# A hybrid transformer in one kernel: the modulation products moved from the attention stage into the MLP, unsplit, in four column groups

## The chip, the cores and the metric

The kernel runs on one core of one Trainium2 chip, as one launch. The metric is the device time in microseconds (us); lower is better. Before the change the median of three runs was 2794.55 us.

## The reference, cut to what matters

All is float32. A first block of two layers mixes dilated attention and an mLSTM, then an MLP; a second block of two mixers (MLA, gated linear attention) is modulated by a condition. What the change concerns is the condition's path: it depends on the inputs alone and is first read after the MLP of layer 1.

```
# first_block, for l in range(2), x is [512, 1024]
h = rms_norm(x, norm_mix_w[l]);  z = h @ w_in[l] + b_in[l]
ya = dilated_mixture_attention(aq, ak, av)          # 8 heads of 64
qk = silu(causal_short_conv(z[..., mq, mk]))        # mLSTM, 4 heads of 128
hm = mlstm_chunkwise(mq, mk, mv, mi, mf)
x = x + (sigmoid(ga) * (ya @ w_proj_att) + sigmoid(gb) * (yb @ w_proj_mlstm)) @ w_out[l]
x = x + square(relu(rms_norm(x, norm_mlp_w[l]) @ w_ff1[l])) @ w_ff2[l]     # 1024 -> 4096 -> 1024

def modulation(cond, w, bias):                      # w is [1024, 3072]
    m = silu(cond) @ w + bias
    return split(m, 3)                              # shift, scale, gate

# second_block, for i in range(2)
sx, scx, gx = modulation(c, ada_w[i], ada_b[i])     # for the tokens
sc, scc, gc = modulation(c_ctx, ada_w[i], ada_b[i]) # for the context
hx = rms_norm(x, norm_g[i]) * (1 + scx) + sx        # and hc with sc, scc
x = x + gx * yx                                     # after the mixer
```

## The kernel before, in words

Five programs, one for each engine, are written out in order by hand; semaphores join them. Nothing is scheduled afterwards: an engine works in the order in which its program was written and waits where it is told to.

**Weights.** All big products use a split: a float32 matrix is a rounded part `hi` (fp32r) and the rest `lo`, and a product is three matmuls, hi·hi, lo·hi, hi·lo (L699 to L701). Weights come in units of 1 MB, [128, 4, 512], in the order of one plan. SP loads unit i into one of two stages (`sp_weights`, L653) once unit i-2 is split. ScalarE makes `hi` (`act_split`, L663) when TensorE is done with unit i-2, VectorE makes `lo` (`dve_split`, L672). Both are one unit ahead of TensorE. A unit against 512 tokens is 48 matmuls of 512 columns, four steps of 12.

**Weaving.** A stage of an engine is a generator that yields after each step. `run((a, 3), (b, 2))` takes three steps of a, two of b, and so on; when one ends, the other runs alone. All of PE (TensorE), ACT (ScalarE) and DVE (VectorE) weave the same stages in the same proportion.

**The attention stage of a layer.** 32 rounds (four blocks of 128 queries times eight heads), with 128 to 512 keys. Each has three steps that overlap with the neighbouring rounds: scores of round s (L1137), transposes of the probabilities of s-1 (L1146), values of s-2 (L1156). Between them stand the minimum on VectorE (L1187), the exponential on ScalarE (L1232) and copies on both. After eight heads the output is turned (L1164). Beside it, 3:2, runs the filler: 32 product steps of the mLSTM's inputs (with the convolution on ScalarE, GpSimd and VectorE), the gates' product, then the modulation and the mLSTM's gates, woven 2:1:

```
def pe_filler(self, q, l):
    yield from self.pe_mlstm_inputs(q, l)
    yield from woven((self.pe_modulation(q, l), 2), (self.pe_mlstm_gates(q, l), 1))
```

**The modulation** (L1370 to L1460). Six groups of 512 columns, two units each. The two conditions, hi and lo, are four stationary columns, and a unit is eight matmuls of 512 columns into four rows (L1382, L1383). ScalarE copies the rows, GpSimd's queue loads the bias as a fifth row, and TensorE sums and turns them: four small matmuls for shift and scale (L1395), one of 512 columns for the gates (L1397). VectorE copies the result; the gate rows go to DRAM. The units stand in the plan behind the mLSTM's inputs, so that they go through both splits.

**The MLP of a layer** (L1797 to L1854). Five turns. Turn c widens into hidden chunk c (`f1`: two times two units, PSUM banks 0 to 3, then ReLU and square) and narrows chunk c-1 (`f2`: two times two units, banks 4 to 7, added to x). TensorE goes from unit to unit; nothing stands between.

**GpSimd's queue** issues the small loads (bias rows, the context) and the mLSTM's work in program order.

Of the kernel before, what the change touches and what calls it, by code (L numbers as in the profile page):

```python
# [7 lines left out]
P = 128  # L8
# [10 lines left out]
DEPTH = 2  # L19
# [29 lines left out]
def constants():  # L49
# [150 lines left out]
class Signals:  # L200


    def __init__(self, nc, ctx):
# [17 lines left out]
        self.bias_load = landed("bias_load", 2)  # L221
        self.ada_row_load = landed("ada_row_load", 2)
# [64 lines left out]
        self.cond_hi = done("cond_hi")  # L287
        self.cond_lo = done("cond_lo")
# [76 lines left out]
class Layout:  # L365
# [37 lines left out]
    def kept_tiles(self):  # L403
        place = self.place
        self.end = self.at = 229344 - 2048
        self.slab = [place("row_slab0", [P, P])]
        self.mod_gain = [place(f"mod_gain{i}", [P, 2, 8]) for i in range(DEPTH)]
        self.mod_shift = [place(f"mod_shift{i}", [P, 2, 8]) for i in range(DEPTH)]
        self.cond = place("silu_cond", [P, KT, 2])
        self.cond_split = place("silu_cond_split", [P, KT, 4], F32R)  # L410
        self.mod_cols = place("mod_cols", [P, 2, 16])
        self.rope_work = place("rope_work", [P, 6, XT, 8])
        self.pos_i = place("positions", [P, XT], I32)
        self.pos_f = place("positions_f", [P, XT])
        self.at = self.base + 2 * DM * 4
        self.slab += [place(f"row_slab{i}", [P, P]) for i in (1, 2)]

    def layer_tiles(self):
# [47 lines left out]
        self.mlp_junk = place("mlp_junk", [P, DM])  # L466
        self.mlp_diag = place("mlp_diag", [P, XT, P])
        mlp_end = self.at
# [101 lines left out]
class Kernel(Layout):  # L570
# [19 lines left out]
    def layer_plan(self, l):  # L590
# [5 lines left out]
        for g in range(6):  # L596
            plan += units(f"ada{l}.{g}", self.ins["ada_w_2"][l], 512 * g)
# [772 lines left out]
    def pe_modulation(self, q, i):  # L1370
        S, both = self.S, self.cond_split
        sel = self.cst[0:5, C_SEL2:C_SEL2 + 2]
        for g in range(6):
            b, b2, r = g % 2, 1 - g % 2, self.tok[(9 + g) % 2]
            for u in range(2):
                n, kn, hi, lo = self.weights(f"ada{i}.{g}.{u}")
                q.wait_ge(S.w_lo, n)
                q.wait_ge(S.cond_lo, i)
                if u == 0:
                    self.pe_bank(q, b)  # L1380
                for k in range(4):
                    q.e.matmul(self.ps[0:4, b, :], both[:, 4 * u + k, :], hi[:, k, :], start=(u == 0 and k == 0), stop=False)  # L1382
                    last = q.e.matmul(self.ps[0:4, b, :], both[:, 4 * u + k, :], lo[:, k, :], start=False, stop=(u == 1 and k == 3))  # L1383
                last.then_inc(*S.product.of(("ada", i, g, u)))
                S.product.also(("unit", n))
                yield
            self.full[b] = [(S.mod_copied, (i, g))]
            yield
            q.wait_ge(S.mod_copied, (i, g))
            q.wait_ge(S.ada_row_load, (i, g))  # L1390
            q.wait_ge(S.setup_load, "constants")
            self.pe_bank(q, b2)
            if g < 4:
                for m in range(4):
                    last = q.e.matmul(self.ps[:, b2, 2 * m:2 * m + 2], r[0:5, m * P:(m + 1) * P], sel, start=True, stop=True)  # L1395
            else:
                last = q.e.matmul(self.ps[0:2, b2, :], sel, r[0:5, :], start=True, stop=True)  # L1397
            last.then_inc(*S.mod_turned.of((i, g)))
            self.full[b2] = [(S.mod_columns, (i, g))]

    def act_modulation(self, q, i):
        S, cond, both = self.S, self.cond, self.cond_split
        if i:
            q.wait_ge(S.cond_lo, i - 1)
        q.e.activation(cond[:, :, :], self.cols[:, COND:COND + 16].rearrange("p (c k) -> p k c", c=2), ACT.Silu).then_inc(*S.act.of())
        q.wait_ge(S.act, LAST)
        q.e.activation(both[:, :, 0:2], cond[:, :, :], ACT.Copy).then_inc(*S.cond_hi.of(i))
        for g in range(6):
            for u in range(2):
                self.act_split(q)  # L1410
                yield
            r = self.tok[(9 + g) % 2]
            q.wait_ge(S.product, ("ada", i, g, 1))
            self.mod_row_free(q, i, g)
            q.e.activation(r[0:4, :], self.ps[0:4, g % 2, :], ACT.Copy).then_inc(*S.mod_copied.of((i, g)))
            yield

    def mod_row_free(self, q, l, g):

        S = self.S  # L1420
        if g == 0:
            q.wait_ge(S.qk_turned, (l, "ak", 3))
        elif g == 1:
            q.wait_ge(S.if_turned, l)
        else:
            q.wait_ge(S.mod_turned, (l, g - 2))

    def dve_modulation(self, q, i):
        S, both, mod, gain, shift = self.S, self.cond_split, self.mod_cols, self.mod_gain[i], self.mod_shift[i]
        q.wait_ge(S.cond_hi, i)  # L1430
        q.e.tensor_tensor(both[:, :, 2:4], self.cond[:, :, :], both[:, :, 0:2].bitcast(F32), ALU.subtract).then_inc(*S.cond_lo.of(i))
        for g in range(6):
            b2, r = 1 - g % 2, self.tok[(9 + g) % 2]
            for u in range(2):
                self.dve_split(q)
                yield
            yield
            q.wait_ge(S.mod_turned, (i, g))
            if g < 4:
                q.e.tensor_copy(mod[:, :, 4 * g:4 * g + 4], self.ps[:, b2, 0:8].rearrange("p (m c) -> p c m", m=4)).then_inc(*S.mod_columns.of((i, g)))  # L1440
            else:
                q.e.tensor_copy(r[0:2, :], self.ps[0:2, b2, :]).then_inc(*S.mod_columns.of((i, g)))
        ng = self.cols[:, NORM_G + 8 * i:NORM_G + 8 * i + 8]
        q.wait_ge(S.mod_columns, (i, 3))
        q.e.tensor_copy(shift[:, :, :], mod[:, :, 0:8])
        q.e.tensor_scalar(gain[:, :, :], mod[:, :, 8:16], 1.0, None, ALU.add).then_inc(*S.dve.of())
        q.wait_ge(S.dve, LAST)
        q.e.tensor_tensor(gain[:, :, :], gain[:, :, :], ng.unsqueeze(1).broadcast_to([P, 2, 8]), ALU.mult).then_inc(*S.dve.of())

    def pool_modulation(self, q, i):  # L1450

        S = self.S
        for g in range(6):
            r = self.tok[(9 + g) % 2]
            self.mod_row_free(q, i, g)
            q.e.dma_start(r[4:5, :], self.ins["ada_b_2"][i, 512 * g:512 * g + 512].unsqueeze(0)).then_inc(*S.ada_row_load.of((i, g)))
            if g >= 4:
                q.wait_ge(S.mod_columns, (i, g))
                q.e.dma_start(self.gate_rows[i][:, (g - 4) * 512:(g - 3) * 512], r[0:2, :]).then_inc(*S.gate_store.of((i, g)))

# [65 lines left out]
    def pe_filler(self, q, l):  # L1526
        yield from self.pe_mlstm_inputs(q, l)
        yield from woven((self.pe_modulation(q, l), 2), (self.pe_mlstm_gates(q, l), 1))

    def act_filler(self, q, l):  # L1530
        yield from self.act_mlstm_inputs(q, l)
        self.act_mqk_silu(q, l)
        yield from woven((self.act_modulation(q, l), 2), (self.act_mlstm_gates(q, l), 1))

    def dve_filler(self, q, l):
        yield from self.dve_mlstm_inputs(q, l)
        yield from woven((self.dve_modulation(q, l), 2), (self.dve_mlstm_gates(q, l), 1))
# [5 lines left out]
    def pool_mlstm(self, q, l):  # L1543
# [4 lines left out]
        q.wait_ge(S.gate_store, (l, 5))  # L1548
# [70 lines left out]
    def dve_mlstm(self, q, l):  # L1619
        S, rs, den = self.S, self.tiny[:, 100:100 + XT * MH], self.tiny[:, 96:98]  # L1620
        q.wait_ge(S.gate_store, (l, 5))
        q.wait_ge(S.gate_store, (l, 4))
# [175 lines left out]
    def pe_mlp(self, q, l):  # L1798
        S = self.S
        run((self.pe_norm(q, ("mlp", l), self.x_tiles(), KT, self.mlp_diag, range(8)), 1))  # L1800
        for c in range(5):
# [3 lines left out]
            for g in range(2 * (c > 0)):  # L1805
                run((self.pe_tokens(q, ("f2", l, c - 1, g), self.halves(f"f2.{l}.{c - 1}.{g}"), [(self.up[(c - 1) % 2], t) for t in range(XT)], 512,
                                    self.SIDE, lambda t, c=c, g=g: [(S.added, (l, c - 1, g, t))],
                                    lambda k, j, c=c: q.wait_ge(S.hidden_lo, (l, 8 * (c - 1) + 7))), 1))

    def act_mlp(self, q, l):  # L1810
        S = self.S
        gain = self.cols[:, NORM_MLP + 8 * l:NORM_MLP + 8 * l + 8]
        run((self.act_norm(q, ("mlp", l), self.hx, XT, KT, gain, range(8)), 1))
        for c in range(5):
# [13 lines left out]
            for g in range(2 * (c > 0)):  # L1828
                for end, t in self.act_units(q, self.halves(f"f2.{l}.{c - 1}.{g}"), XT):
                    if end and c == 4 and g == 1:  # L1830
                        self.act_square(q, self.after_mlp(l), t, self.x[:, t, :], self.mlp_junk, (S.added, (l, 3, 1, t)))

    def dve_mlp(self, q, l):
# [3 lines left out]
        for c in range(5):  # L1837
# [11 lines left out]
            for g in range(2 * (c > 0)):  # L1849
                for end, t in self.dve_units(q, self.halves(f"f2.{l}.{c - 1}.{g}"), XT):  # L1850
                    if end:
                        part = self.x[:, t, g * 512:(g + 1) * 512]
                        q.wait_ge(*self.made(("f2", l, c - 1, g), t))
                        q.e.tensor_tensor(part, self.ps[:, 4 + t, :], part, ALU.add).then_inc(*S.added.of((l, c - 1, g, t)))  # L1854

# [1075 lines left out]
    def pool_program(self, q):  # L2931
        self.pool_setup(q)
        for l in range(DEPTH):
# [3 lines left out]
            self.pool_mlstm_inputs(q, l)  # L2937
            self.pool_modulation(q, l)
            self.pool_mlstm(q, l)
        self.pool_context(q)  # L2940
# [152 lines left out]
```

## Time and profile before

| | us | |
|---|---|---|
| three runs | 2787.89, 2794.55, 2801.84 | median 2794.55 |
| the profiled execution | 2796.22 | its span 2794.4, granted clock 0.955 |
| TensorE busy | 2586.9 | 93% of the span |
| VectorE, ScalarE, GpSimd busy | 1318.8, 1042.5, 149.4 | 47%, 37%, 5% |
| transfers | 202.11 MB | mean 72 GB/s |
| last chain | | 79% TensorE, 8% VectorE, 8% ScalarE |
| the modulation's loads | 24 of 1024 KB | 5.1 to landing, on SP's queue |

In the rows further down, each begins with a start and a duration in us, or with a line of the program; `L1382` is line 1382 of the kernel before. A matmul in float32 (not fp32r) shows as two instructions. A busy time of TensorE holds the latency of each matmul (0.39 us for 512 columns), more than the distance to the next. "idle" in square brackets is the time in which the engine stood still before the row, and what ended it.

### The profile page before, as it was taken

To read this page: it belongs to the slowest core of one execution; us is meant where nothing else is said; L and a number is where in the kernel's file an instruction comes from. 1 tells how busy PE (TensorE), PEld (TensorE's weight loads), DVE (VectorE), ACT (ScalarE), POOL (GpSimd) and SP (SyncE) were. 2 spreads that over 40 slices of the span, in tenths; PEclk is the share of its full clock that TensorE was granted. 3 is DMA by queue.
4 is the path that set the end of the run, shared out by engine and by line. 5 is a ranking of instruction groups with operands and counts; after the bars stand their busy time and mean duration, and the time that the engine had idled before them with its cause. 6 is when DMAs were issued, how large, how long until landed. Compare 5 with 4: busy or idle time off the path is not lost.

```text
span 2794.4 us, 31267 instructions
## 1 busy us (share of the span) xinstructions
PE 2586.9 (93%) x12647; PEld 2091.6 (75%) x12647; DVE 1318.8 (47%) x2512; ACT 1042.5 (37%) x1647; POOL 149.4 (5%) x199
## 2 busy tenths in 40 slices
PE   7997899899999999799989999899999999898887
PEld 6774477788888776357878888788888987687675
DVE  4444556444433443455544434333666664432574
ACT  3324423242331332443333223233555552542562
POOL 1220100000000031010000000000000000001320
PEclk9997899999999999789999999999999999899988
DMA  4223312222322221331233232211000001121001
GB/s 146 80 77 97 125 61 82 85 91 91 102 95 93 84 92 54 121 110 62 77 105 97 93 104 91 80 51 40 17 17 23 31 8 41 54 76 60 31 8 46
DMA packets 103470, 202.11 MB, mean 72 GB/s; under 512 B 7513, under 2 KB 10344, under 8 KB 103200
## 3 DMA queue, kind: packets, MB, share of 16 engines
q1 hardware_dynamic: 100192, 193.09, 21.3%
q0 software_dynamic: 3136, 7.04, 0.9%
q8 instruction: 100, 1.64, 0.2%
q14 instruction: 42, 0.34, 0.0%
HBM read 198.00 MB, written 2.11 MB: 72 GB/s over the span
## 4 chain that ended last, share of the span: by engine, by line
PE 79%; DVE 8%; ACT 8%; issue 3%; POOL 1%; DMA 0%; SPq 0%; DVEq 0%; ACTq 0%; POOLq 0%
PE ps L699 20%; PE ps L701 20%; PE ps L700 20%; PE ps L2209 3%; ACT w_hi L663 2%; PE ps L794 2%; PE ps L2193 2%; DVE w_lo L672 2%; PE ps L1137 1%; PE ps L1382 1%; PE ps L1383 1%; PE ps L2690 1%; PE ps L2370 1%; PE ps L2079 1%; PE ps L1156 1%
## 5 line engine op out<-in xcount | busy, mean ns | idle before, releaser
L672 DVE TENSOR_TENSOR w_lo<-w_stage,w_hi 128x2048 fp32r<-128x2048 f32 (+4 forms) x188 | 412.7, 2196 | 652.3 <-ACT w_hi L663 652.2
L663 ACT ACTIVATE w_hi<-w_stage 128x2048 fp32r<-128x2048 f32 (+4 forms) x188 | 343.2, 1827 | 655.8 <-PE ps L701 647.0
L699 PE MATMUL ps<-hx_hi,w_hi 128*128 128x512 f32 (+2 forms) x984 | 396.0, 402 | 2.7 <-DVE w_lo L672 2.7
L700 PE MATMUL ps<-hx_lo,w_hi 128*128 128x512 f32 (+2 forms) x984 | 385.8, 392 | 0.0
L701 PE MATMUL ps<-hx_hi,w_lo 128*128 128x512 f32 (+2 forms) x984 | 385.6, 392 | 0.0
L699 PE MATMUL ps<-w_hi,hx_hi 128*128 128x512 f32 (+1 forms) x576 | 230.9, 401 | 0.0
L701 PE MATMUL ps<-w_hi,hx_lo 128*128 128x512 f32 (+1 forms) x576 | 223.7, 388 | 0.0
L700 PE MATMUL ps<-w_lo,hx_hi 128*128 128x512 f32 (+1 forms) x576 | 223.7, 388 | 0.0
L699 PEld LDWEIGHTS ps<-hx_hi,w_hi 128*128 128x128 f32 (+2 forms) x984 | 184.1, 187 | 50.9 <-issue 8.1
L701 PEld LDWEIGHTS ps<-hx_hi,w_lo 128*128 128x128 f32 (+2 forms) x984 | 183.9, 187 | 42.0
L700 PEld LDWEIGHTS ps<-hx_lo,w_hi 128*128 128x128 f32 (+2 forms) x984 | 184.3, 187 | 41.1 <-issue 1.4
L699 PE MATMUL ps<-w_hi,hidden_hi 128*128 128x512 f32 x512 | 199.2, 389 | 0.0
L700 PE MATMUL ps<-w_lo,hidden_hi 128*128 128x512 f32 x512 | 199.2, 389 | 0.0
L701 PE MATMUL ps<-w_hi,hidden_lo 128*128 128x512 f32 x512 | 199.2, 389 | 0.0
L1232 ACT ACTIVATE prob<-prob,tiny 128x128 f32<-128x128 f32 (+3 forms) x64 | 35.9, 562 | 251.3 <-DVE tiny L1187 251.3
L701 PEld LDWEIGHTS ps<-w_hi,hx_lo 128*128 128x128 f32 x576 | 110.1, 191 | 23.0
L700 PEld LDWEIGHTS ps<-w_lo,hx_hi 128*128 128x128 f32 x576 | 110.3, 192 | 20.9
L699 PEld LDWEIGHTS ps<-w_hi,hx_hi 128*128 128x128 f32 x576 | 110.3, 192 | 20.6
L2209 PE MATMUL ps<-mla_v,mla_probT 128*128 128x64 f32 x896 | 111.0, 270 | 0.3
L700 PEld LDWEIGHTS ps<-w_lo,hidden_hi 128*128 128x128 f32 x512 | 96.1, 188 | 20.0
L699 PEld LDWEIGHTS ps<-w_hi,hidden_hi 128*128 128x128 f32 x512 | 96.1, 188 | 19.9
L701 PEld LDWEIGHTS ps<-w_hi,hidden_lo 128*128 128x128 f32 x512 | 96.1, 188 | 19.9
(445 smaller groups left out, 4448.3 us busy)
## 6 DMA issues: line engine op xcount, KB each, us to landing
w_stage<-in_w_ff SPq DMA_DIRECT2D x64, 1024.0 KB, 5.2
w_stage<-in_w_in SPq DMA_DIRECT2D x44, 1024.0 KB, 5.0
w_stage<-in_ada_w SPq DMA_DIRECT2D x24, 1024.0 KB, 5.1
w_stage<-in_gla_w_in SPq DMA_DIRECT2D x12, 1024.0 KB, 5.1
w_stage<-in_w_out SPq DMA_DIRECT2D x8, 1024.0 KB, 5.1
w_stage<-in_mla_w_in SPq DMA_DIRECT2D x6, 1024.0 KB, 5.1
w_stage<-in_w_proj_att SPq DMA_DIRECT2D x4, 1024.0 KB, 5.1
w_stage<-in_w_proj_mlstm SPq DMA_DIRECT2D x4, 1024.0 KB, 5.1
```

What stands on the lines that cost most here:

```text
L663: q.e.activation(hi, self.staged(i), ACT.Copy).then_inc(*S.w_hi.of(i))
L672: q.e.tensor_tensor(lo, self.staged(i), hi.bitcast(F32), ALU.subtract).then_inc(*S.w_lo.of(i))
L699: e.matmul(out, a[0], b[0], start=start, stop=False)
L700: e.matmul(out, a[0], b[1], start=False, stop=False)
L701: return e.matmul(out, a[1], b[0], start=False, stop=stop)
L794: last = q.e.matmul(self.ps[:, b, j * P:(j + 1) * P], tiles[lo + j][:, k * P:(k + 1) * P], diag[:, lo + j, :], start=True, stop=True)
L1137: q.e.matmul(self.ps[:, b, 0:n], self.qT[hp:hp + AHD, h // 2, i * P:(i + 1) * P], self.kT[hp:hp + AHD, h // 2, 0:n], start=True, stop=True ...
L1156: last = q.e.matmul(self.ps[:, 7, 0:AHD], self.probT[u % 2][:, j * P:(j + 1) * P], self.av[:, j, h * AHD:(h + 1) * AHD], start=(j == 0), s ...
L1232: q.e.activation(p, p, ACT.Exp, bias=self.tiny[:, 64 + h:65 + h], scale=-1.0, accum_out=self.tiny[:, 72 + h:73 + h]).then_inc(*S.att_exp.o ...
L1382: q.e.matmul(self.ps[0:4, b, :], both[:, 4 * u + k, :], hi[:, k, :], start=(u == 0 and k == 0), stop=False)
L2193: last = q.e.transpose(s[:, j * P:(j + 1) * P], p[:, j * P:(j + 1) * P], self.ident)
L2209: last = q.e.matmul(self.ps[:, b, 0:LV], p[:, j * P:(j + 1) * P], self.mla_v[:, k0 // P + j, h, :], start=(j == 0), stop=(j == n // P - 1))
```

## The change

The modulation's units leave the plan, and with it the splits and SP's queue. GpSimd's queue loads them, unsplit, into one stage of their own (`ada_stage`, 1 MB). The modulation leaves the attention stage; its steps are called in the MLP, one behind each of the sixteen `f2` units (n = 0 to 15): a unit of the modulation for n < 12, and for even n from 2 to 12 the turn of the group before. The stationary operand is the condition for one of four rows of weights k, padded with zeros to 32 columns; the four matmuls of a unit write to four groups of 32 rows of one PSUM bank, at column positions 0, 32, 64, 96 of the array. The selecting columns of the turn now sum five rows: one from each group and the bias in row 2. Attention is woven 3:1 with what is left beside it, on all three engines. `ada_row` lies over the MLP's junk tile, so the square of x at the end of the MLP waits for the gate rows' stores.

```diff
 def constants():
-        c[[r, 2 + r, 4], C_SEL2 + r] = 1.0
+        c[[r, 32 + r, 64 + r, 96 + r, 2], C_SEL2 + r] = 1.0
...
 def layer_plan(self, l):
-        for g in range(6):
-            plan += units(f"ada{l}.{g}", self.ins["ada_w_2"][l], 512 * g)
...
 def pe_filler(self, q, l):
         yield from self.pe_mlstm_inputs(q, l)
-        yield from woven((self.pe_modulation(q, l), 2), (self.pe_mlstm_gates(q, l), 1))
+        yield from self.pe_mlstm_gates(q, l)
...
 def pe_mlp(self, q, l):
+                for n, _ in enumerate(product):
+                    if n % XT == XT - 1:
+                        self.pe_modulation(q, l, 4 * (c - 1) + 2 * g + n // XT)
...
+    def pe_modulation(self, q, l, n):
+        if n and n % 2 == 0 and n <= 12:
+            g = n // 2 - 1
+            b, r, sel = 2 + g % 2, self.ada_row[g % 2], self.cst[:, C_SEL2:C_SEL2 + 2]
+            q.wait_ge(S.mod_copied, (l, g))
+            q.wait_ge(S.ada_row_load, (l, g))
...
+        if n < 12:
+            g, half = n // 2, n % 2
+            q.wait_ge(S.ada_load, (l, n))
+            q.wait_ge(S.cond, l)
+            if half == 0:
+                self.pe_bank(q, g % 2)
+            for k in range(4):
+                last = q.e.matmul(self.ps[32 * k:32 * k + 32, g % 2, :], self.cond[:, 4 * half + k, :], self.ada_stage[:, k, :],
+                                  start=(half == 0), stop=(half == 1), tile_position=(0, 32 * k))
+            last.then_inc(*S.mod_product.of((l, n)))
...
+    def act_modulation(self, q, l, n):
+        if n < 12 and n % 2:
+            q.wait_ge(S.mod_product, (l, n))
+            self.mod_row_free(q, l, g)
+            q.e.activation(self.ada_row[g % 2][:, :], self.ps[:, g % 2, :], ACT.Copy).then_inc(*S.mod_copied.of((l, g)))
...
+    def pool_modulation(self, q, l):
+        q.wait_ge(S.normed, (("mlp", l), KT - 1, 0))
+        q.e.memset(self.cond[:, :, :], 0.0).then_inc(*S.cond_zeroed.of(l))
+        w = self.ins["ada_w_2"][l].rearrange("(k p) n -> p k n", p=P)
+        for g in range(6):
+            for half in range(2):
+                if 2 * g + half:
+                    q.wait_ge(S.mod_product, (l, 2 * g + half - 1))
+                q.e.dma_start(self.ada_stage[:, :, :], w[:, 4 * half:4 * half + 4, 512 * g:512 * g + 512]).then_inc(...)
+            r = self.ada_row[g % 2]
+            q.wait_ge(S.mod_copied, (l, g))
+            q.e.dma_start(r[2:3, :], self.ins["ada_b_2"][l, 512 * g:512 * g + 512].unsqueeze(0)).then_inc(...)
...
 def pe_program(self, q):            # the same on ACT and DVE
-            run((self.pe_attention(q, l), 3), (self.pe_filler(q, l), 2))
+            run((self.pe_attention(q, l), 3), (self.pe_filler(q, l), 1))
```

On ScalarE, in layer 0, the mLSTM's SiLU comes with half of the attention still to do. `prob` is the softmax's exponential, `w_hi` a weight split, `gates` the mLSTM's gates, `token_tile` (L1415) the copy of modulation rows. Before:

```order
L1366 ACTIVATE mlstm_qk<-mlstm_qk 128x2048 x2
L1405 ACTIVATE silu_cond<-feature_columns 128x16
L1407 ACTIVATE silu_cond_split<-silu_cond 128x8x2
L663 ACTIVATE w_hi<-w_stage_54 128x2048
L663 ACTIVATE w_hi<-w_stage_55 128x2048
L1232 ACT_TABLE_LOAD
L1232 ACTIVATE prob_94,tiny<-prob_94,tiny 128x384
L1241 ACTIVATE probT_95<-ps 128x384
L1466 ACTIVATE gates<-gates 128x16
L1468 ACTIVATE gates<-gates 128x16
L1470 ACT_TABLE_LOAD
L1470 ACTIVATE gates<-gates 128x16
```

With the change, the same place on ScalarE: the last softmax round (512 keys), then the copy of the input/forget gates, SiLU and gates.

```order
L1234 ACTIVATE prob_92,tiny<-prob_92,tiny 128x512
L1243 ACTIVATE probT_93<-ps 128x512
L1250 ACTIVATE y_att_hi<-ps 128x4x128
L665 ACTIVATE w_hi<-w_stage_55 128x2048
L1288 ACTIVATE token_tile_88<-ps 8x512
L1368 ACT_TABLE_LOAD
L1368 ACTIVATE mlstm_qk<-mlstm_qk 128x2048 x2
L1375 ACTIVATE gates<-gates 128x16
L1377 ACT_TABLE_LOAD
L1377 ACTIVATE gates<-gates 128x16
L1379 ACT_TABLE_LOAD
L1379 ACTIVATE gates<-gates 128x16
```

The gates' chain no longer stands among softmax rounds; it follows the last of them, with none beside it.

On TensorE, in the MLP of layer 0, the border of two `f2` units (`w0`, `w1` are the two weight buffers, `hidden0` the chunk that is narrowed). Before:

```order
L700 MATMUL ps<-w0_lo_57,hidden0_hi_112 128x512
L701 MATMUL ps<-w0_hi_56,hidden0_lo_113 128x512
L699 MATMUL ps<-w1_hi_58,hidden0_hi_112 128x512
L700 MATMUL ps<-w1_lo_59,hidden0_hi_112 128x512
L701 MATMUL ps<-w1_hi_58,hidden0_lo_113 128x512
```

With the change, such a border behind the third `f2` unit (n = 2):

```order
L702 MATMUL ps<-w1_lo_59,hidden0_hi_110 128x512
L703 MATMUL ps<-w1_hi_58,hidden0_lo_111 128x512
L1786 MATMUL ps<-constant_columns_49,ada_row0_121 128x2 x4
L1798 MATMUL ps<-ada_stage_123,silu_cond_120 32x512 x4
L701 MATMUL ps<-w0_hi_56,hidden0_hi_110 128x512
L702 MATMUL ps<-w0_lo_57,hidden0_hi_110 128x512
```

Four small matmuls of the turn and the four of the unit now stand between two units of the MLP.

## Rows read from the trace of the kernel before

**Rows 1.** Busy time by stretch: two halves of attention, layer 1's attention, an MLP.
```profile
core 0: us, PE busy (x) PEld busy (x) DVE busy (x) ACT busy (x) POOL busy (x), PEclk, DMA share, GB/s
102.10:221.00 118.90, 111.93 (x504) 86.41 (x504) 51.03 (x110) 37.48 (x70) 29.70 (x20) 0.97 0.21 67
221.00:333.40 112.40, 88.59 (x376) 44.74 (x374) 54.30 (x103) 52.04 (x69) 3.49 (x7) 0.80 0.38 122
996.40:1228.00 231.60, 200.81 (x878) 131.41 (x878) 105.33 (x213) 89.63 (x140) 33.19 (x27) 0.89 0.29 94
577.00:915.00 338.00, 335.61 (x1481) 277.67 (x1479) 136.54 (x128) 100.97 (x103) 0.42 (x4) 1.00 0.30 97
```

**Rows 2.** TensorE in order of time, first half (start, duration, idle before).
```profile
115.86 0.48 PE L1137 MATMUL ps<-att_kT,att_qT 64*128 64x128 f32 x2
...
122.22 0.49 PE L1137 MATMUL ps<-att_kT,att_qT 64*128 64x128 f32 x2
...
154.29 0.70 PE L1137 MATMUL ps<-att_kT,att_qT 64*128 64x256 f32 x2
...
169.16 0.70 PE L1137 MATMUL ps<-att_kT,att_qT 64*128 64x256 f32 x2
...
176.08 0.70 PE L1137 MATMUL ps<-att_kT,att_qT 64*128 64x256 f32 x2
...
198.44 0.39 PE L700 MATMUL ps<-w_lo,hx_hi 128*128 128x512 f32 x1
...
203.24 0.39 PE L700 MATMUL ps<-w_lo,hx_hi 128*128 128x512 f32 x1
```

**Rows 3.** All engines in order of time, layer 0, 225 to 270.
```profile
227.49 0.41 PE L1268 MATMUL ps<-constant_columns,token_tile 8*128 8x8 f32 x4 [0.68 <-ACT token_tile L1286]
...
231.40 3.71 ACT L1366 ACTIVATE mlstm_qk<-mlstm_qk 128x2048 f32<-128x2048 f32 x2
...
242.31 0.91 PE L1137 MATMUL ps<-att_kT,att_qT 64*128 64x384 f32 x2
...
243.54 0.78 PE L1156 MATMUL ps<-att_v,probT 128*128 128x64 f32 x6
...
245.69 1.28 ACT L1470 ACT_TABLE_LOAD   x1
...
247.45 0.56 DVE L1485 TENSOR_TENSOR gates<-gates 128x4 f32<-128x4 f32 x3
...
248.06 0.61 PE L1506 MATMUL ps<-gates,constant_columns 128*128 128x16 f32 x2 [3.75 <-DVE gates L1485]
...
249.03 1.65 PE L1137 MATMUL ps<-att_kT,att_qT 64*128 64x384 f32 x2
...
258.19 0.67 PE L1513 MATMUL ps<-constant_columns,gates 128*4 128x128 f32 x4
...
266.87 1.20 DVE L1495 TENSOR_TENSOR_SCAN running_max_row<-ps,zero_row 4x512 f32<-4x512 f32 x1
```

**Rows 4.** TensorE in order of time, second half of the attention.
```profile
283.51 1.05 PE L1395 MATMUL ps<-constant_columns,token_tile 5*128 5x2 f32 x8 [1.30 <-ACT token_tile L1415]
...
322.61 1.02 PE L1397 MATMUL ps<-token_tile,constant_columns 5*2 5x512 f32 x2
323.56 1.12 PE L1137 MATMUL ps<-att_kT,att_qT 64*128 64x512 f32 x2
...
326.12 1.12 PE L1137 MATMUL ps<-att_kT,att_qT 64*128 64x512 f32 x2
```

**Rows 5.** Longest wait in the MLP (us, times, longest); a group's weight loads.
```profile
ACT w_hi L663 <- PE ps L701: 196.4, 23, 9.0
...
L699 PEld LDWEIGHTS ps<-w_hi,hidden_hi 128*128 128x128 f32 x512 | 96.1, 188 | 19.9
```

**Rows 6.** Transfers: queue, count, KB each, median us to landing.
```profile
w_stage<-in_w_ff SPq DMA_DIRECT2D x64, 1024.0 KB, 5.2
...
context_residual<-in_ctx POOLq DMA_DIRECT2D x1, 1024.0 KB, 5.4
```

More of the change, by code:

```diff
@@ L466, in layer_tiles @@
         self.mlp_junk = place("mlp_junk", [P, DM])
+        diag_at = (self.at + 31) // 32 * 32
         self.mlp_diag = place("mlp_diag", [P, XT, P])
+        self.cond = self.view("silu_cond", [P, KT, 32], diag_at)
+        self.ada_row = [self.view(f"ada_row{i}", [P, 512], diag_at - 4096 + 2048 * i) for i in range(2)]
+        self.ada_stage = place("ada_stage", [P, 4, 512])
         mlp_end = self.at
@@ L1366, in act_mqk_silu @@
             q.e.activation(self.mqk[:, 4 * part:4 * part + 4, :], self.mqk[:, 4 * part:4 * part + 4, :], ACT.Silu).then_inc(*S.mqk.of((l, part)))
[L1370 to L1448, printed above, removed]
@@ L1805, in pe_mlp @@
             for g in range(2 * (c > 0)):
[L1806 to L1808 removed]
+                product = self.pe_tokens(q, ("f2", l, c - 1, g), self.halves(f"f2.{l}.{c - 1}.{g}"), [(self.up[(c - 1) % 2], t) for t in range(XT)], 512,
+                                         self.SIDE, lambda t, c=c, g=g: [(S.added, (l, c - 1, g, t))],
+                                         lambda k, j, c=c: q.wait_ge(S.hidden_lo, (l, 8 * (c - 1) + 7)))
+                for n, _ in enumerate(product):
+                    if n % XT == XT - 1:
+                        self.pe_modulation(q, l, 4 * (c - 1) + 2 * g + n // XT)
     def act_mlp(self, q, l):
@@ L1854, in dve_mlp @@
                         q.e.tensor_tensor(part, self.ps[:, 4 + t, :], part, ALU.add).then_inc(*S.added.of((l, c - 1, g, t)))
+                    if t == XT - 1:
+                        self.dve_modulation(q, l, 4 * (c - 1) + 2 * g + end)
+    def pe_modulation(self, q, l, n):
+        S = self.S
+        if n and n % 2 == 0 and n <= 12:
[3 more added lines that the diff above has]
+            q.wait_ge(S.ada_row_load, (l, g))
+            self.pe_bank(q, b)
+            if g < 4:
+                for m in range(4):
+                    last = q.e.matmul(self.ps[:, b, 2 * m:2 * m + 2], r[:, m * P:(m + 1) * P], sel, start=True, stop=True)
+            else:
+                last = q.e.matmul(self.ps[0:2, b, :], sel, r[:, :], start=True, stop=True)
+            last.then_inc(*S.mod_turned.of((l, g)))
+            self.full[b] = [(S.mod_columns, (l, g))]
+        if n < 12:
[8 more added lines that the diff above has]
+            last.then_inc(*S.mod_product.of((l, n)))
+            if half:
+                self.full[g % 2] = [(S.mod_copied, (l, g))]
```

71 lines of the change are left out of this document (49 added, 22 removed).

## The prediction

> **What bounds the kernel now.** I read the split into stretches first [rows 1], then TensorE in order of time inside the attention stage [rows 2, 3], then the waits of the MLP [rows 5] and the transfers [rows 6]. The reader is to see two regimes. In the MLP, TensorE is busy 335.61 of 338.00 us at a granted clock of 1.00 [rows 1]: whatever is put between its products there is paid in full. The attention stage falls into two halves. In the first (102.10 to 221.00) TensorE is busy 111.93 of 118.90 us at 0.97, because each round of attention has two product steps beside it. By 221 these products are used up, with half of the 32 heads' rounds still to do. In the second half (221.00 to 333.40) the modulation stands beside them: TensorE is busy 88.59 of 112.40 us at a mean clock of 0.80, so some of it runs at the lower of the two levels, 1.2 GHz in place of 2.4. The cause is seen at 248.06: TensorE waited 3.75 us for the gates, and the next scores took 1.65 us where they took 0.91 before [rows 3]. ScalarE and VectorE also split twelve modulation units per layer there, in line with the softmax. Layer 1 repeats it: 996.40 to 1228.00 is 231.60 us, against 231.30 us from 102.10 to 333.40.
>
> **The attention stage, with the modulation out and the weave 3:1.** 96 steps of attention, three to a round, give 32 rounds. The products beside them are 16 (mlstm q and k), 8 (v) and 8 (output gate), also 32, so each round now has one. Then attention is over, and the input/forget gates follow alone.
> - Products: a matmul of 512 columns goes every 0.2286 us (198.44 to 203.24 is 21 of them [rows 2]), a step of 12 takes 2.743 us, 32 steps 87.8 us.
> - Attention's own part of a round: with 128 keys 6.36 us from 115.86 to 122.22, less two steps (5.49), 0.87; with 256 keys 6.92 (169.16 to 176.08) less 5.49, 1.43; with 384 keys 242.31 to 244.32, the end of the values, 2.01 [rows 3]; with 512 keys 323.56 to 326.12, a round with nothing beside it, 2.56 [rows 4]. Eight rounds of each: 55.0 us.
> - The turn of the output after each eighth head: the first round that holds one lasts 14.87 us (154.29 to 169.16) against 6.92, so 7.95 more. I take 2.0 for each of the other three, 14.0 in all.
> - Not in these terms: the first 118.90 us hold 87.8 + 8 x 0.87 + 8 x 1.43 + 7.95 + 2.0 = 116.2, so 2.7 are unexplained (splits and convolution ahead of the softmax on ScalarE and VectorE). Over 32 rounds, 5.4.
> - The tail after attention, which before lay among the rounds and is now a serial chain: 24 gate matmuls, 5.5; the wait for ScalarE's copy, 0.7 (227.49); SiLU of q and k, a table load of 1.28 (as at 245.69) and 3.71; three short activations of 0.2 with two table loads, 3.2; VectorE's sums 0.8; TensorE 1.0 (248.06 to 249.03); VectorE 0.4; TensorE 0.7; the scan 1.2 [rows 3]; eight hand-offs of 0.1. Together 19.3. Nothing covers it on TensorE, and the product after it starts at the lower clock, as the one at 333 does now.
>
> A layer's stage comes to 87.8 + 55.0 + 14.0 + 5.4 + 19.3 = 181.5 us against 231.3 and 231.6, so 49.9 less, and 99.9 less for two layers. That the softmax chain still fits in one step: between the end of a round's scores and their transposes lie the values, one product step and the next scores, at 128 keys about 3.6 us, against min, exp and hand-offs of about 1 us, and up to 1.9 + 2.3 us of a split once in four rounds. Where that overlaps badly, 1 us is lost; it is in the 5.4 in part.
>
> **The modulation in the MLP.** Per layer twelve units, each after one of the narrowing units, on TensorE's path:
> - Four fp32 matmuls of 512 columns onto four groups of 32 columns. One fp32 matmul is two instructions, one after the other: at 322.61 two passes take 0.95 us to the next instruction [rows 4], 0.43 each when the break is taken off. No row shows two column groups at work, so the bounds: all four side by side, 0.86 us; all in a row, 3.44. TensorE starts its instructions in program order, and the two passes of one matmul need the same columns. If the next group's first pass can run beside the second pass of the one before, there are five slots, 2.15 us, which is also midway between the ends. I take that: 24 x 2.15 = 51.6 us (20.6 to 82.6).
> - Breaks: a matmul lasts 0.39 and the next starts after 0.23, so to run the array empty costs 0.16, and a weight load that nothing hides 0.19 [rows 2, 5]. Once per unit at the small end 0.2, on both sides 0.7. I take 0.5: 12.0 us (4.8 to 16.8).
> - Turning the rows: eight groups of four small matmuls at 1.05 (283.51) and four of the 512-column kind at 0.95 [rows 4], 12.2 us.
>
> The Trainium skill, "TensorEngine Tiling (Array Packing)", Key Properties, says that a change of the tiling mode, not only of the tile, drains TensorE. That speaks against the change, since 24 units switch there and back. No row here shows a change of mode; by that rule the break lies at its dear end, 16.8 us, and the sum would be 4.8 us later.
>
> Hidden: ScalarE waits 196.4 us in the MLP for products before it may split [rows 5], so the 0.6 us copies of the modulation, two SiLU table loads and VectorE's small copies have room; splits are one unit ahead. If that cover went, each copy would cost 0.6 us, 7 us in all. The 24 weight loads that leave SP's queue gain nothing, since SP was not late.
>
> The new wait is TensorE's for the modulation weights. There is one buffer, so a load starts when the unit before has been multiplied, and behind it on TensorE stands the next narrowing product. It has one unit of 48 matmuls, 10.9 us. A 1 MB load from the same queue landed in 5.4 us, and the weights' own take 5.2 [rows 6]. The two end to end take 10.6, and a load after an odd unit starts some 1.5 us later (copy and bias row first) but has 1 us of turning more. I cost this at nothing, with little to spare.
>
> **Sum.** -99.9 + 51.6 + 12.0 + 12.2 = -24.1 us. The profiled execution took 2796.2 us (span 2794.4 and 1.8 around it), so 2772.1; the median of the runs shown is 1.7 below it, so 2770 us.
>
> **Rivals.**
> 1. All four groups side by side. The Trainium skill, "TensorE: Matmul & The Clock Gate", Packing small matmuls, gives a packed group the time of one matmul and about 4 ns per further tile, and no row here bears on it. As a mechanism in rows: 0.86 per unit, 20.6 us for 24, sum -55.1, 2739 us. For it: different columns have nothing to wait for. Against it: passes start in order, and the second pass of each matmul needs the first to be through.
> 2. The groups run one after the other: 82.6 us, sum +6.9, 2801 us, no change that can be told. For it: every row shows TensorE with one matmul's columns in flow at a time. Against: no row has two free groups to show.
> 3. The loads come late (slower). Eighteen of the 24 loads have only one unit to land in. It decides from about 12.2 us after the product, where 18 waits of 1.3 us eat the 24.1. At 16 us each wait is 5 us, and like the one of 3.75 us at 248.06 it leaves TensorE at half speed for some 2.5 us more: 18 x 7.5 = 135 us, 2905 us. Against it: 5.4 us landing, DMA busy share 0.30 in the MLP [rows 1].
> 4. One product step is too little to hide the softmax chain, and the rounds don't shrink as the sum says. With 1.5 us of waiting in each of 64 rounds less the 5.4 per layer already counted, 85 us come back: 2855 us. Against it: chains of about 1 us before a 3.6 us slot. At a third of that, 2798 us.
>
> **How the numbers follow.** My forecast (five slots) 0.50, own range 2750 to 2792; rival 1 0.13; rival 2 0.26; rival 3 0.06; rival 4 0.05, mostly in its mild form. A measurement of this kernel tells about 0.5% from no change, 14 us, so faster means under 2780.6 and slower over 2808.5. Faster: 0.36 from the forecast, 0.13 from rival 1, 0.04 from the others, 0.53. Same: 0.13 + 0.17 from rival 2 + 0.02, 0.32. Slower: 0.01 + 0.05 + 0.06 + 0.03, 0.15. The range reaches from rival 1 with its dear breaks (2735) to rival 2 with dear breaks (2806), and leaves out the rest of these and the late loads.
>
> **What would show it.** From the first scores to the first spread of the mLSTM about 181 us in each layer, TensorE's clock near 1.0 up to the gates, then some 11 us idle. One product step between rounds; rounds of 3.6 to 5.3 us. In the MLP, the first to last instruction of a modulation unit about 2.2 us (0.9 or 3.5 by the first two rivals), the stretch about 38 us longer per layer, and no wait on the modulation's load. Wrong would be: a wait there, a clock under 1.0 in the MLP, or an attention stage over 195 us.

## The result, and the profile after

The median of four runs is 2721.84 us (2718.01 to 2727.15) against 2796.55 us for the kernel before beside it: a ratio of 0.9732 [0.9714, 0.975], faster by 75 us. The profiled execution took 2718.01 us (span 2716.2, granted clock 0.968), 78.2 less than the 2796.22 of before. The forecast was 2770 us, its range 2735 to 2806.

The page of the kernel after: busy time and instructions of TensorE and of both halves of the split.

```profile
PE 2531.7 (93%) x12647; PEld 2059.9 (76%) x12647; DVE 1265.0 (47%) x2486; ACT 1004.3 (37%) x1625; POOL 167.8 (6%) x225
...
L674 DVE TENSOR_TENSOR w_lo<-w_stage,w_hi 128x2048 fp32r<-128x2048 f32 (+4 forms) x164 | 358.1, 2184 | 552.0 <-ACT w_hi L665 551.9
L665 ACT ACTIVATE w_hi<-w_stage 128x2048 fp32r<-128x2048 f32 (+4 forms) x164 | 297.6, 1816 | 536.3 <-PE ps L703 536.3
```

The 24 modulation units are gone from both splits: 164 units are left of 188. The splits themselves were hardly what TensorE waited for: in the second half of layer 0's attention before, two waits for one came to 0.6 us. The time lies in the attention stage, here cut into first half, end of the first half, second half and tail (busy time and count by engine; then TensorE's granted clock, the DMA share and GB/s).

```profile
102.50:180.00 77.50, 72.37 (x329) 53.09 (x329) 38.61 (x98) 34.29 (x68) 27.08 (x17) 0.96 0.18 58
180.00:221.00 41.00, 39.99 (x198) 28.58 (x196) 19.58 (x47) 11.70 (x23) 0.55 (x1) 1.00 0.13 33
221.00:254.80 33.80, 32.76 (x172) 24.30 (x172) 11.68 (x37) 6.49 (x16) 0.00 (x0) 1.00 0.19 63
254.80:277.00 22.20, 11.16 (x52) 6.04 (x52) 6.10 (x12) 12.48 (x12) 1.07 (x2) 0.74 0.18 60
```

Against [rows 1]: from the first scores to the mLSTM's first spread it is 174.5 us (layer 1: 958.92 to 1133.59, 174.7) where it was 231.3 and 231.6. The whole of it up to 254.80 runs near full clock, where before the second half had 0.80. The next rows are TensorE in order of time: a round with 512 keys, a turn of the output, the gates behind attention, and in the MLP a modulation unit and a turn of its rows (start, duration, idle time before and its releaser).

```profile
224.23 1.12 PE L1139 MATMUL ps<-att_kT,att_qT 64*128 64x512 f32 x2
...
229.52 1.12 PE L1139 MATMUL ps<-att_kT,att_qT 64*128 64x512 f32 x2
...
137.11 1.09 PE L1166 MATMUL ps<-constant_columns,y_tok 128*128 128x128 f32 x4 [3.01 <-ACT probT L1243]
...
272.74 0.61 PE L1415 MATMUL ps<-gates,constant_columns 128*128 128x16 f32 x2 [8.58 <-DVE gates L1394]
...
277.01 1.20 PE L1468 MATMUL ps<-running_max_row,constant_columns 4*128 4x512 f32 x1
...
603.23 0.39 PE L703 MATMUL ps<-w_hi,hidden_lo 128*128 128x512 f32 x1
603.54 1.06 PE L1798 MATMUL ps<-ada_stage,silu_cond 128*32 128x512 f32 x8
604.54 0.50 PE L701 MATMUL ps<-w_hi,hidden_hi 128*128 128x512 f32 x1
...
627.44 0.39 PE L703 MATMUL ps<-w_hi,hidden_lo 128*128 128x512 f32 x1
...
627.67 0.95 PE L1786 MATMUL ps<-constant_columns,ada_row 128*128 128x2 f32 x8
...
628.54 0.64 PE L1798 MATMUL ps<-ada_stage,silu_cond 128*32 128x512 f32 x4
```

A unit with its eight passes (two to each fp32 matmul) holds TensorE from 603.54 to 604.54. From the last product to the next it is 1.31 us; a product alone is followed after 0.23, so the unit costs 1.08, breaks included. No idle time stands before it. How the passes lie is read by counting those alive in narrow stretches inside the unit (the columns are TensorE's busy time and passes, weight loads, GpSimd, clock, DMA).

```profile
603.50:603.60 0.10, 0.06 (x4) 0.06 (x8) 0.00 (x0) 1.00 0.00 0
603.60:603.80 0.20, 0.20 (x4) 0.10 (x8) 0.00 (x0) 1.00 0.00 0
603.80:604.00 0.20, 0.20 (x5) 0.00 (x0) 0.00 (x0) 1.00 0.00 0
604.00:604.20 0.20, 0.20 (x8) 0.00 (x0) 0.00 (x0) 1.00 0.00 0
604.20:604.40 0.20, 0.20 (x4) 0.00 (x0) 0.00 (x0) 1.00 0.00 0
```

Four passes are in flight from the first 0.1 us on; near 604.0 these end and the other four begin (eight seen in one stretch). All four groups work side by side, pass against pass. The Trainium skill, "TensorE: Matmul & The Clock Gate", Part 3 on packing small matmuls, gives a packed group the span of one matmul and some 4 ns per further tile. The trace agrees on the span, for fp32 with its two passes; the few ns are finer than these rows show.

### The profile page after: what moved, and what is told of

Its sections match the earlier page's. It is cut to its first block, busy times and chain, and to the rows that moved or that the text cites. A ratio compares the mean times of both kernels' runs of the same rounds, so it can differ in the third digit from the quotient of the medians.

```text
span 2716.2 us, 31188 instructions
## 1 busy us (share of the span) xinstructions
PE 2531.7 (93%) x12647; PEld 2059.9 (76%) x12647; DVE 1265.0 (47%) x2486; ACT 1004.3 (37%) x1625; POOL 167.8 (6%) x225
## 4 chain that ended last, share of the span: by engine, by line
PE 81%; DVE 8%; ACT 7%; issue 2%; POOL 1%; DMA 0%; SPq 0%; DVEq 0%; POOLq 0%; ACTq 0%
PE ps L701 21%; PE ps L703 21%; PE ps L702 21%; PE ps L2213 3%; PE ps L796 2%; PE ps L2197 2%; ACT w_hi L665 2%; PE ps L1139 1%; DVE w_lo L674 1%; PE ps L1158 1%; PE ps L1798 1%; PE ps L1148 1%; PE ps L2694 1%; PE ps L2374 1%; PE ps L2083 1%
## 5 line engine op out<-in xcount | busy, mean ns | idle before, releaser
L674 DVE TENSOR_TENSOR w_lo<-w_stage,w_hi 128x2048 fp32r<-128x2048 f32 (+4 forms) x164 | 358.1, 2184 | 552.0 <-ACT w_hi L665 551.9
L665 ACT ACTIVATE w_hi<-w_stage 128x2048 fp32r<-128x2048 f32 (+4 forms) x164 | 297.6, 1816 | 536.3 <-PE ps L703 536.3
L703 PEld LDWEIGHTS ps<-hx_hi,w_lo 128*128 128x128 f32 (+2 forms) x984 | 184.9, 188 | 42.5
L701 PEld LDWEIGHTS ps<-w_hi,hidden_hi 128*128 128x128 f32 x512 | 96.1, 188 | 37.7 <-issue 18.5
L701 PEld LDWEIGHTS ps<-w_hi,hx_hi 128*128 128x128 f32 x576 | 109.4, 190 | 19.6
L702 PEld LDWEIGHTS ps<-w_lo,hidden_hi 128*128 128x128 f32 x512 | 96.2, 188 | 19.4
L2213 PEld LDWEIGHTS ps<-mla_v,mla_probT 128*128 128x128 f32 x896 | 107.5, 192 | 0.9 <-ACT mla_probT L2234 0.9
```

Source lines behind the costliest of these rows:

```text
L665: q.e.activation(hi, self.staged(i), ACT.Copy).then_inc(*S.w_hi.of(i))
L674: q.e.tensor_tensor(lo, self.staged(i), hi.bitcast(F32), ALU.subtract).then_inc(*S.w_lo.of(i))
L701: e.matmul(out, a[0], b[0], start=start, stop=False)
L702: e.matmul(out, a[0], b[1], start=False, stop=False)
L703: return e.matmul(out, a[1], b[0], start=False, stop=stop)
L2213: last = q.e.matmul(self.ps[:, b, 0:LV], p[:, j * P:(j + 1) * P], self.mla_v[:, k0 // P + j, h, :], start=(j == 0), stop=(j == n // P - 1))
```

## The experiments

Each kernel was timed against the kernel before on the same chip; ratios are to that. In the recorded expectations e2 is the move alone, with the old weave. Edits are to the kernel after unless said.

**Control.** The kernel after, unaltered.

> The changed kernel once more, unaltered, as the base for the three beside it: 0.9732 of before, [0.9714, 0.975], so about 2722 us.

2719.74 us, ratio 0.9716 [0.9699, 0.9733].

### Which part of the change gives the gain?

**The weave alone.** The kernel before, with only its proportion changed; all three engines alike.

```diff
-            run((self.pe_attention(q, l), 3), (self.pe_filler(q, l), 2))
+            run((self.pe_attention(q, l), 3), (self.pe_filler(q, l), 1))
```

> The kernel before with nothing but the weave at 3:1: the modulation, split, then follows attention alone with the gates. Theory (moving the modulation gives the gain, the weave by itself little): the woven part ends at about 255 us as in the changed kernel, then 12 units bound by splits and loads at about 5 us each; a stage of 220 to 235 us against 231, 2775 to 2805 us in all. Rival (the weave is the gain): 50 us less than before, 2745.

2785.77 us, 0.9954 [0.9936, 0.9972]: 14 us. Its attention stage in two stretches, to the last round and after it:

```profile
102.00:255.00 153.00, 145.86 (x697) 106.83 (x696) 70.38 (x180) 53.05 (x108) 27.56 (x18) 0.98 0.17 52
255.00:328.80 73.80, 50.77 (x182) 20.09 (x180) 32.98 (x30) 39.06 (x33) 4.00 (x8) 0.79 0.53 171
```

The woven part is as short as in the kernel after (153.0 against 152.3). Then the last product steps, the modulation and the gates stand without attention for 73.8 us, with TensorE 23 us idle, and the stage takes 226.8. The time is as the theory had it; that the move by itself gives the gain, as it also says, the next run denies.

**The move alone.** The kernel after with the old proportion; all three engines alike.

```diff
-            run((self.pe_attention(q, l), 3), (self.pe_filler(q, l), 1))
+            run((self.pe_attention(q, l), 3), (self.pe_filler(q, l), 2))
```

> The change with the modulation moved, but attention woven 3:2 as before. Theory (the gain comes from taking the modulation out, and a round is bound by TensorE with or without products beside it): the first 16 rounds take 119 us as before, the other 16 rounds run alone at 2.0 and 2.56 us with the gates' chain among them, a stage of 165 to 170 us against 174.5, so 10 to 20 us less than the control, 2702 to 2712. Rival (the 3:1 weave is what gives the gain: rounds without products wait for the softmax chain): 16 rounds lose 1 us or more each per layer, 2740 us or more.

2782.82 us, 0.9944 [0.993, 0.9959]: 17 us. The stage lasts from 102.5 to 306.56, 204 us, not the 165 to 170 of my theory. Two halves and a piece of the second, then TensorE at the gates and in a round with 512 keys that has nothing beside it:

```profile
102.50:221.00 118.50, 112.21 (x503) 86.46 (x501) 51.02 (x110) 36.95 (x69) 29.17 (x19) 0.97 0.21 67
221.00:311.00 90.00, 76.17 (x253) 49.13 (x254) 26.46 (x82) 31.82 (x56) 0.54 (x1) 0.56 0.05 14
250.00:300.00 50.00, 49.62 (x153) 32.68 (x154) 16.25 (x54) 12.62 (x31) 0.00 (x0) 0.50 0.00 1
```

```profile
240.16 0.61 PE L1415 MATMUL ps<-gates,constant_columns 128*128 128x16 f32 x2 [9.29 <-DVE gates L1394]
...
276.97 2.07 PE L1139 MATMUL ps<-att_kT,att_qT 64*128 64x512 f32 x2
...
281.62 1.22 PE L1139 MATMUL ps<-att_kT,att_qT 64*128 64x512 f32 x1
```

With the 9.29 us wait the clock falls to the lower level, 1.2 GHz, and attention by itself does not bring it back: from 250 to 300 it is 0.50, though TensorE is busy 49.62 of the 50 us. The round takes 4.65 us where [rows 4], with nothing beside it but at full clock, have 2.56. In the kernel after, the same round with a whole product step (2.74 us) beside it takes 5.29: only 0.64 us more than the slow round without one. That is what the proportion buys, and a reading by durations at full clock can't see it.

So the weave alone gives 14 us, the move alone 17, both together 80 (control): some 49 us come only with both edits. With the weave alone the modulation is left without attention; with the move alone attention is left without products. Either way a stretch of low clock remains.

**A proportion between.** 5:2 instead of 3:1 on all three engines.

```diff
-            run((self.pe_attention(q, l), 3), (self.pe_filler(q, l), 1))
+            run((self.pe_attention(q, l), 5), (self.pe_filler(q, l), 2))
```

> The change with attention woven 5:2, so that the 38 steps beside it end with attention's 96 and the gates' chain no longer follows alone. Theory (the 22 us tail, some 12 of them idle on TensorE, is the cost that 3:1 leaves): about 10 us less per layer, 2700 us. Rival (steps out of phase with the rounds put transposes or values right behind what they wait for): no gain or a loss, 2722 to 2760.

2769.23 us, 0.9894 [0.9877, 0.991], 50 us slower than 3:1: the theory fell, and the loss is larger than the rival's. The stage by stretch, and two of the waits:

```profile
102.50:180.00 77.50, 66.29 (x263) 50.78 (x264) 30.67 (x78) 27.03 (x55) 20.07 (x12) 0.87 0.17 55
180.00:220.00 40.00, 36.81 (x169) 28.04 (x169) 17.66 (x40) 12.02 (x22) 6.69 (x5) 0.96 0.12 34
220.00:268.00 48.00, 46.99 (x226) 32.80 (x225) 18.46 (x47) 13.08 (x26) 1.08 (x2) 1.00 0.16 50
276.00:298.50 22.50, 12.64 (x50) 9.75 (x50) 4.77 (x18) 9.38 (x12) 0.00 (x0) 0.55 0.00 1
```

```profile
172.18 0.75 PE L1158 MATMUL ps<-att_v,probT 128*128 128x64 f32 x4 [3.06 <-DVE y_tok L1211]
...
283.51 0.61 PE L1415 MATMUL ps<-gates,constant_columns 128*128 128x16 f32 x2 [9.20 <-DVE gates L1394]
```

The stage lasts from 101.94 to 298.54, 196.6 us. Two things are seen. With five steps to two a product step falls at a changing place in the round, where 3:1 puts one step at the same place in every round; waits like the one at 172.18 appear, and the clock is 0.87 up to 180. And the gates' chain is not covered: TensorE still waits 9.20 us for it, and what is left of attention then runs without products at 0.55 from 276 on, as in the move alone, while the stretch before it (220 to 268) had 1.00. How the loss divides between the two was not measured.

**Is it the clock, and not the softmax chain?** The move alone (e2), with 26 steps of three needless 512-column matmuls into a free bank behind the gates' part.

```diff
         yield from self.pe_mlstm_gates(q, l)
+        self.pe_bank(q, 0)
+        for _ in range(26):
+            for _ in range(3):
+                q.e.matmul(self.ps[:, 0, :], self.hx.hi[:, 0, 0:P], self.hx.hi[:, 1, :], start=True, stop=True)
+            yield
```

> The 3:2 weave of e2 with 26 steps of three needless matmuls of 512 columns (into a free PSUM bank, never read) behind the gates, two steps in a round of attention. They add 78 matmuls of 0.23 us, 18 us per layer at full clock. Theory (e2 lost its second half to the lower clock, since attention alone does not bring it back): rounds of 512 keys take 2.56 + 1.4 = 4.0 us in place of 4.64, the granted clock returns to 1.00 there, and the kernel is up to 10 us per layer faster than e2 in spite of the added work, 2763 to 2783 us. Rival (the rounds are held up by the softmax chain, and the clock is only a sign of it): 10 to 18 us more per layer than e2, 2803 to 2819 us.

2782.57 us, 0.993 [0.9908, 0.9951], the same as without them (2782.82). The trace tells why:

```profile
246.00:262.00 16.00, 15.37 (x54) 10.73 (x55) 4.55 (x16) 2.72 (x8) 0.00 (x0) 0.61 0.00 1
262.00:306.00 44.00, 42.12 (x217) 28.62 (x216) 14.44 (x47) 13.84 (x28) 0.54 (x1) 1.00 0.01 4
```

```profile
278.64 1.12 PE L1139 MATMUL ps<-att_kT,att_qT 64*128 64x512 f32 x2
279.69 0.66 PE L1148 MATMUL ps<-constant_columns,prob 128*128 128x128 f32 x4
280.19 1.00 PE L1158 MATMUL ps<-att_v,probT 128*128 128x64 f32 x8
281.00 1.64 PE L1441 MATMUL ps<-hx_hi 128*128 128x512 f32 x6
282.57 0.69 PE L1139 MATMUL ps<-att_kT,att_qT 64*128 64x512 f32 x1
```

From 262 on the clock is 1.00, the scores take 1.12 where they took 2.07, and the round 3.93 where it took 4.65, though it holds more work. So the clock was the cause of the long rounds. It came back only some 20 us behind the gates (0.61 from 246 to 262), and the added matmuls take part of the gain: the stage ends 3 us sooner (303.55), and by the time of the whole kernel that small gain isn't shown.

### What does a modulation unit cost?

**One, two and four groups.** All four matmuls into one group; into two by turns (0, 1, 0, 1); into two as pairs (0, 0, 1, 1). `start`, `stop` and the rows that the turning sums follow. The line that differs:

```diff
+                j = 0          # one group
+                j = k % 2      # two by turns
+                j = k // 2     # two pairs
-                last = q.e.matmul(self.ps[32 * k:32 * k + 32, g % 2, :], ..., tile_position=(0, 32 * k))
+                last = q.e.matmul(self.ps[32 * j:32 * j + 32, g % 2, :], ..., tile_position=(0, 32 * j))
```

> All four matmuls of a modulation unit go to one column group and accumulate there (the turn then sums two rows, not five). Theory (the unit is short because four column groups run side by side): eight passes of 0.43 us one after the other, 3.5 us per unit against 1.0, 24 units, 60 us more than the changed kernel, 2780 us. Rival (a pass for 32 columns is short by itself): 2722 us.

> Two column groups in the order 0, 1, 0, 1. Theory: four passes' time, 1.75 us per unit, 24 x 0.75 = 18 us more than the changed kernel, 2740 us. Rival (the forecast's staggering, where a group's second pass holds up the next matmul): about 2.2 us per unit, 28 us more.

> Two column groups in the order 0, 0, 1, 1. If the passes are issued in the program's order and the second matmul of a group holds up what stands behind it: the third starts only with the fourth pass of the first group, seven passes' time, 3.0 us per unit, 48 us more than the changed kernel, 2770 us. If the engine takes a free group ahead of a waiting one, as for 0, 1, 0, 1: 18 us more, 2740 us.

One group: 2785.53 us, 0.9958 [0.9942, 0.9974]. By turns: 2737.56, 0.9788 [0.9768, 0.9808]. Pairs: 2741.46, 0.9803 [0.977, 0.9836]. The first unit of each, and the product after it, one fence for each in that order; behind the pairs, how many passes are alive in the unit's first 0.1 us and in the 0.3 after:

```profile
605.80 3.62 PE L1799 MATMUL ps<-ada_stage,silu_cond 128*32 128x512 f32 x8
609.35 0.50 PE L701 MATMUL ps<-w_hi,hidden_hi 128*128 128x512 f32 x1
```

```profile
602.18 1.91 PE L1799 MATMUL ps<-ada_stage,silu_cond 128*32 128x512 f32 x8
604.02 0.50 PE L701 MATMUL ps<-w_hi,hidden_hi 128*128 128x512 f32 x1
```

```profile
601.37 1.92 PE L1799 MATMUL ps<-ada_stage,silu_cond 128*32 128x512 f32 x8
603.22 0.50 PE L701 MATMUL ps<-w_hi,hidden_hi 128*128 128x512 f32 x1
```

```profile
601.35:601.45 0.10, 0.08 (x2) 0.08 (x4) 0.00 (x0) 1.00 0.00 0
601.45:601.75 0.30, 0.30 (x2) 0.07 (x4) 0.00 (x0) 1.00 0.00 0
```

3.55, 1.84 and 1.85 us against 1.00 with four groups: TensorE's time falls as one group, two, four work at once. Times 24 the rows give +61, +20 and +20; the medians against the kernel after (2721.84) give +64, +16 and +20. The pairs decide a second question. In program order their first two matmuls use the same group, and passes of one group don't overlap (3.55 us for the eight). Yet two passes run from the start, so the third matmul began beside the first, ahead of the second that waited for its group. My theory of starts in program order (2770 us) falls, and with it the staggering of the forecast (2.2 us for 0, 1, 0, 1, where 1.84 was measured). The Trainium skill, "TensorE: Matmul & The Clock Gate", Part 3, says that matmuls start and end strictly in the order of the program; with free and busy column groups this measurement says otherwise for the start, and the measurement decides.

**Each unit multiplied twice.** The four matmuls are issued again, accumulating, so that the modulation's sums are doubled.

```diff
-            for k in range(4):
+            for k, again in [(k, again) for again in (0, 1) for k in range(4)]:
```

> Each unit of the modulation is multiplied twice, so the products before the bias are twice their value; all else as changed. Theory (a unit costs what TensorE spends on it, all of it on the path): 0.9 us more for each of 24, 21 us, 2743 us. Rival (hidden, since TensorE waits for something else there): 2722 us.

2740.77 us, 0.98 [0.9778, 0.9822]: 19 us more than the kernel after. The unit:

```profile
602.55 1.92 PE L1798 MATMUL ps<-ada_stage,silu_cond 128*32 128x512 f32 x16
604.41 0.50 PE L701 MATMUL ps<-w_hi,hidden_hi 128*128 128x512 f32 x1
```

1.86 in place of 1.00: four more matmuls add 0.86, which is one fp32 matmul, and 24 x 0.86 = 20.6 us. The units lie wholly on the path, and of the 1.08 of each, 0.22 is the break.

### Can the tail be covered?

**Products inside the gates' chain.** The gates' matmuls go to free banks 6 and 7, and the first four product steps of the gate projection move into their chain; SiLU of q and k stands ahead of it on ScalarE. TensorE's part:

```diff
-            run((self.pe_mlstm(q, l), 1), (self.pe_projection(q, l), 1))
+            gates, rest = self.pe_mlstm_gates(q, l), self.pe_projection(q, l)
+            for _ in range(3):
+                next(rest)
+            next(gates)
+            next(rest)
+            run((gates, 1))
+            run((self.pe_mlstm(q, l), 1), (rest, 1))
```

> The change with the first four product steps of the gate projection taken into the gates' chain: three after the transposes of the gates, one after the sums, the gates in PSUM banks 6 and 7. Theory (of the 22.2 us between the last round of attention and the mLSTM some 10 us are TensorE waiting in order for the gates, and most of the rest runs at half clock): 8 to 12 us less per layer, 2698 to 2706 us. Rival (the steps that are taken out are missed later, in the mLSTM's stage, whose waits then show): 2722 us.

2709.37 us, 0.968 [0.9664, 0.9695]: faster than both kernels: 10 us below the control and 12 below the kernel after, where I expected 16 to 24. The tail, then TensorE in it:

```profile
254.80:275.00 20.20, 19.35 (x89) 12.87 (x88) 4.46 (x11) 13.69 (x12) 1.07 (x2) 1.00 0.22 66
```

```profile
271.65 0.39 PE L1415 MATMUL ps<-gates,constant_columns 128*128 128x16 f32 x2 [0.18 <-DVE gates L1394]
...
277.14 1.24 PE L1464 MATMUL ps<-running_max_row,constant_columns 4*128 4x512 f32 x2
...
279.74 0.79 PE L701 MATMUL ps<-hx_hi,w_hi 128*128 128x512 f32 x1 [1.36 <-DVE w_lo L674]
```

The wait of 8.58 is 0.18, the clock 1.00, and the spread starts where it did (277.14) with four steps, 11 us of products, already done. From there to the first narrowing product of the MLP it is 310.36 us against 315.59 in the kernel after, 5.2 less per layer, as the whole shows. TensorE's busy time there falls by 8.7 (302.49 to 293.79), and its idle time grows by 3.5 (13.10 to 16.57). One piece of that is in the last row: the projection's second unit now waits 1.36 us for its split, a new wait. From the spread to 500 us such waits come to 5.6 us where the kernel after has 3.0, so the rival holds in part. By the granted clock some 20 us of that stretch lie at the lower level, where the kernel after has 15: by my estimate this lengthens the products by up to 3 us, a part of why the busy time fell by less than 11. The rest was not taken apart.

## Why the prediction was wrong

The direction was as forecast, and so were the rounds of attention beside a product step. The mechanism of a modulation unit was not, and the low clock that the change takes out of attention has another reach than I gave it. By the profiled executions the sum of -24.1 becomes:

| term | predicted | measured | difference |
|---|---|---|---|
| units and breaks, 24 | 63.6 | 24 x 1.08 = 25.9 | -37.7 |
| turns, 12 | 12.2 | eight of 0.87 for 1.05: 10.8 | -1.4 |
| attention, two layers | 2 x 181.5 | 174.5 and 174.7 | -13.8 |

That is -77.0 against -78.2 measured. The closeness is in part luck, for stretches outside the sum moved too: the MLPs up to the next stage grew by 21.2 and 21.3 us, 42.5 in all, where units and turns make 36.7; from the first spread to the first narrowing product a layer takes 2.3 and 2.1 us less; and the last mixer (from 2304.18 on) takes 3.2 less. Why was not taken apart.

**The step that failed: "there are five slots, 2.15 us".** I had a row for one fp32 matmul and none for two groups. From the two passes of each matmul and a start in program order I built a staircase, took the middle of the bounds, and held it against the rival with all groups side by side. The counts of passes alive in the unit show no staircase; in the two pairs it was not the order of the program that held a pass back, but its own columns. The lower bound (0.86) was the value, 20.6 us for 24 in place of 51.6: with the break of 0.22 it gives 1.08. The rival's mechanism was right, at a chance of 0.13; its 2739 us was still 17 too late, because it shared the other terms of my sum. The lower end of the range was mis-summed as well: rival 1 with dear breaks (16.8) gives -50.3 and 2744 us, with cheap ones (4.8) -62.3 and 2732; neither is 2735.

**The break, 0.5 predicted: 0.22 measured**, at the small end of its bounds (0.2). All that a switch of the tiling mode there and back costs is in this 0.22; the dear end, 0.7, did not come.

**Attention, 181.5 predicted: 174.5.** The round was right: 512 keys and one step 5.29 us (2.743 + 2.56 = 5.30 predicted). The last product step ends, and the gates' 24 matmuls begin, at 257.37, inside the stretch called tail above. Up to there the woven part is 154.9 us against 162.2, because of the turns and the 5.4 unexplained: products and own parts leave 12.1 us for them, not 19.4. I had taken 7.95 for the first turn from a round where TensorE waited 4.88 us in the old weave (160.41); in the new one it waits 3.01, and the round is 6.0 longer than its neighbours. The two turns after it lengthen theirs by 1.4, not 2.0. From 257.37 on it is 19.6 us against 19.3, with 11.0 idle, as I had said ("some 11").

**What the prediction did not see.** It costed the rounds at full clock and took the low clock before for the trace of one wait, at 248.06; there the clock was already 0.50 from 232 to 237, with a wait of 5.99 us that ended at 235.82. The runs show a state that lasts: once a long wait has lowered the clock, attention without products beside it stays at 1.2 GHz for the rest of the stage. The attention term came near only because one step beside each round avoids that state, for which my sum had no reason, so that part is luck; for the move alone, the same arithmetic was 35 us per layer too low.

**Rivals.** Late loads: no wait on the modulation's weights in any of the 24 units. The transfers' row for them (count, KB each, median us to landing) is as costed, 5.6 us against a decision point of 12.2:

```profile
ada_stage<-in_ada_w POOLq DMA_DIRECT2D x24, 1024.0 KB, 5.6
```

The exposed softmax chain hardly shows at 3:1 (TensorE idle 2.1 us from 180.00 to 254.80) but does at 5:2. One after the other, at 3.55 per unit, is the one-group experiment: 2785.5 us. The MLP, from its first narrowing product to layer 1's first scores, grew by 21.2 us in layer 0 (345.2 to 366.4), not 38; units and turns by the rows above make 18.4 of it.

## What to carry to other kernels

Price a stretch of short matmuls at both clocks before deciding what to weave into it: here a product step in every round cost a quarter of its length against rounds at the lower clock (0.64 of 2.74 us), and taking it away left the stretch behind a long wait at half speed. At full clock the same step costs its whole length (5.29 against 2.56). Where two edits each remove what the other needs as cover, measure them apart and together, since neither alone shows its worth. Matmuls with 32 output columns belong in different column groups: in this kernel four fp32 ones cost one matmul plus a break; if no row shows two groups at work, the case of all side by side deserves as much weight as the serial one.

## What the hardware showed that I had not expected

- Four column groups take their fp32 passes side by side, four passes within 0.1 us, eight in 1.00 us.
- A matmul for a free column group starts ahead of an earlier one whose group is busy (pairs 1.85 us, by turns 1.84).
- TensorE was busy 49.62 of 50 us and still granted 0.50 of its clock while the work was attention's short matmuls behind a 9.29 us wait; with three 512-column matmuls between the steps it came back to 1.00.
